# A four-layer decoder trunk on eight cores: hidden blocks taken two tiles at a time, and the squares of each root mean square summed before the ones-matmul

### What is the reference?

```python
# x (8, 2048, 1024) float32, 4 layers, mixers A, B, C, A
def rmsnorm(x, g):
    return x * rsqrt(mean(x * x, -1) + EPS) * g

def channel_mlp(h, w1, w2):                 # w1 (1024, 4096), w2 (4096, 1024)
    return square(relu(h @ w1)) @ w2

for i in range(4):
    h = rmsnorm(x, norm_mix[i])
    x = x + mixer[i % 3](h)                 # A: chunked gMLP gating, u and v of width 3072
                                            # B: pooling over windows of 2, 4, 8, 16
                                            # C: GLU, causal convolution of 31, layernorm, silu, linear
    x = x + channel_mlp(rmsnorm(x, norm_mlp[i]), w1[i], w2[i])
return rmsnorm(x, norm_final)
```

### What does the change do?

The matmul with ones runs once on a sum of eight squares that POOL makes with seven dependent additions, between its weight loads. The MLP takes units in fours: blocks 2q and 2q+1 with tiles 0 and 1, then with tiles 2 and 3. The root mean squares of tiles 0 and 1 move into the end of the mixer, those of tiles 2 and 3 come after the w1 parts of units 2 and 3. Those of the next layer's tiles 0 and 1 come after the w1 parts of units 29 and 30. The buffers of the scaled tiles are laid out anew, so that tiles 0 and 1 have memory that is free before the mixer's end. In mixer C the w1 parts of units 0 and 1 run between the output products, the layernorm's inverse root is Ln and Exp on ACT instead of a root on ACT and a reciprocal on DVE, the second output product goes chunk by chunk as the first did, and the first band weights are cleared and spread earlier.

```diff
+UNITS = [(2 * q + e, 2 * p + j) for q in range(4) for p in range(2) for e in range(2) for j in range(2)]
 # PE
     def pe_stat(pe, k):
         bk = pe_take(pe, ("stat", k))
-        for kc in range(KC):
-            pe.wait_ge(("sq", k, kc))
-            pe.e.matmul(bk[:], lhsT=onesm[:], rhs=sqb[slot(sq_ring, (k, kc))][:], start=(kc == 0), stop=(kc == 7))...
+        pe.wait_ge(("sum", k))
+        pe.e.matmul(bk[:], lhsT=onesm[:], rhs=sqb[slot(sq_ring, (k, 7))][:], start=True, stop=True)...
     def pe_mlp(pe, l):
-            fb, tt = divmod(i, NT)
-            if fb == 0:
-                pe_stat(pe, ("m", l, tt))
...
         for i in range(32):
-            if i + 1 < 32:
-                w1(i + 1)
-            if i > 28:
-                pe_after(pe, l, i - 29)
-            w2(i)
+            if first <= i + 1 < 32:          # first = 2 in the layer of mixer C, else 0
+                pe_w1(pe, l, i + 1)
+            if i in (1, 2):
+                pe_stat(pe, ("m", l, i + 1))
+            if i in (28, 29):
+                pe_after(pe, l, i - 28)
+            pe_w2(pe, l, i)                  # pe_after(pe, l, 2) after its dc 5 when i == 31
         pe_after(pe, l, 3)
 # mixer A, output product of tile tt
                 if dc == 1 and tt + 2 < NT and (l == 0 or tt):
                     pe_stat(pe, ("n", l, tt + 2))
+                if tt == 3 and dc in (1, 3):
+                    pe_stat(pe, ("m", l, dc // 2))
 # mixer C
-        back0()
-        for tt in (2, 3):
...
-            back(tt - 1)
+        back01(0)
+        moments(2)
+        back01(1)
+        pe_stat(pe, ("m", l, 0))
+        moments(3)
+        pe_w1(pe, l, 0)
+        back(2)
+        pe_stat(pe, ("m", l, 1))
+        pe_w1(pe, l, 1)
         back(3)
 # ACT
     def act_mlp(act, l):
...
         for i in range(32):
+            if first <= i + 1 < 32:
+                act_w1(act, l, i + 1)
+            if i in (1, 2):
+                act_prep(act, l, i + 1)      # eight squares, Ln, Exp
+            if i in (28, 29):
+                act_after(act, l, i - 28)
+        def ln_inv(tt):                      # mixer C; DVE's reciprocal goes
+            act.e.activation(out=c_rs[tt % 2], in_=c_rs[tt % 2], func=AF.Ln, ...)
+            act.e.activation(out=c_rs[tt % 2], in_=c_rs[tt % 2], func=AF.Exp, scale=-0.5)...
 # POOL
+    def sum_squares(pool, k):
+        for kc in range(1, KC):
+            s = sqb[slot(sq_ring, (k, kc))]
+            pool.wait_ge(("sq", k, kc))
...
+                pool.wait_ge(("part", k, kc - 1))
...
+            pool.e.tensor_tensor(out=s[:] if kc == 7 else sqsum[:], in0=sqb[slot(sq_ring, (k, 0))][:] if kc == 1 else sqsum[:], in1=s[:], op=ALU.add)...
     def pool_mlp(pool, l):
         for fb in range(8):
             load(pool, ("w1", l, fb), dram["m_w1"][l, fb])
+            if fb == 0:
+                if l == 2:
+                    sum_squares(pool, ("m", l, 0))
+                sum_squares(pool, ("m", l, 1))
+            if fb == 2:
+                sum_squares(pool, ("m", l, 2))
+                sum_squares(pool, ("m", l, 3))
             load(pool, ("w2", l, fb), dram["m_w2"][l, fb])
 # mixer A
                     load(pool, ("wo", l, tt, dp, h), w_out[dp, h])
+                    if (dp, h) == (3, 0):
+                        if tt == 3:
+                            sum_squares(pool, ("m", l, 0))
+                        elif tt < 2 and (l == 0 or tt):
+                            sum_squares(pool, ("n", l, tt + 2))
```

More of the change, by code:

```diff
@@ L220, in sb @@
         return stack.enter_context(nc.sbuf_tensor(name, list(shape), dt))
-    sem_names = ["x_in%d" % i for i in range(10)] + ["pv_in", "consts", "invc", "banks", "stat_mm", "squares", "log", "inv_root",
+    sem_names = ["x_in%d" % i for i in range(10)] + ["pv_in", "consts", "invc", "banks", "stat_mm", "squares", "presum", "log", "inv_root",
                  "inv", "h", "mh", "relu", "hidden", "x_sum", "brow", "v_bias", "masked", "wmb", "gain_bias", "gelu_v", "v_stat",
@@ L242, in build_program @@
     sqb = [sb(f"rsq{i}", (128, 512), BF16) for i in range(NSQ)]
+    sqsum = sb("sqsum", (128, 512), F32)
     sdb = [sb(f"rsd{i}", (128, 512), F32) for i in range(2)]
@@ L247, in build_program @@
     with ExitStack() as ph:
-        h_all = hTp + [sb(f"m_hT{i}", (128, KC, 512), BF16, ph) for i in (2, 3)]
+        m_rs01 = sb("m_rs01", (128, 2, 512), F32, ph)
         m_aT = [sb(f"m_aT{i}", (128, 4, 512), BF16, ph) for i in range(2)]
         m_rl = [sb(f"m_rl{i}", (128, 512), F32, ph) for i in range(2)]
-        m_rstd = sb("m_rstd", (128, NT, 512), F32, ph)
+        h_all = [sb(f"m_hT{i}", (128, KC, 512), BF16, ph) for i in range(2)] + hTp
+        m_rs23 = sb("m_rs23", (128, 2, 512), F32, ph)
+    m_rstd = [m_rs01[:, 0, :], m_rs01[:, 1, :], m_rs23[:, 0, :], m_rs23[:, 1, :]]
     with ExitStack() as ph:
@@ L283, in build_program @@
     c_yT = [c_reg[:, 16384 + dc * 2048:16384 + (dc + 1) * 2048].rearrange("p (b c) -> p b c", c=32) for dc in range(KC)]
-    c_acc = [c_reg[:, dc * 4096:(dc + 1) * 4096].bitcast(F32) for dc in range(KC)]
+    c_regf = c_reg[:].bitcast(F32)
+    c_low = c_regf[:, 0:8192].rearrange("p (t c s) -> p t c s", t=2, c=KC)
+    c_up = c_regf[:, 8192:16384].rearrange("p (c t s) -> p c t s", c=KC, t=2)
     c_rs = [c_y[:].rearrange("p a b -> p (a b)").bitcast(F32), c_rs1[:]]
@@ L288, in build_program @@
     c_cT = [h[:].rearrange("p a b -> p (a b)").bitcast(F32) for h in hTp]
+    mark_sum = [None]
     bank_ring, w_ring, sq_ring, sd_ring = Ring(8), Ring(NSLOT), Ring(NSQ), Ring(2)
@@ L303, in w_slot, with c_acc, mlp_free @@
         return s[:].rearrange("p (a b) -> p a b", a=a)
+    def c_acc(dc, tt):
+        return c_low[:, tt, dc, :] if tt < 2 else c_up[:, dc, tt - 2, :]
+    def mlp_free(l):
+        return {0: ("s", l, 3, 23), 1: ("pooled", 3, 0), 2: ("cent", 1, 7)}[l % 3]
     def before(l, mlp):
@@ L320, in pe_stat @@
         bk = pe_take(pe, ("stat", k))
-        for kc in range(KC):
-            pe.wait_ge(("sq", k, kc))
-            keys = [("sq_taken", k, kc)] + ([("stat", k)] if kc == 7 else [])
-            pe.e.matmul(bk[:], lhsT=onesm[:], rhs=sqb[slot(sq_ring, (k, kc))][:], start=(kc == 0), stop=(kc == 7)).then_inc(*up("stat_mm", *keys))
-    def pe_mlp(pe, l):
-        def w1(i):
-            fb, tt = divmod(i, NT)
-            if fb == 0:
-                pe_stat(pe, ("m", l, tt))
[L331 to L355, removed]
-        for i in range(32):
-            if i + 1 < 32:
-                w1(i + 1)
-            if i > 28:
-                pe_after(pe, l, i - 29)
-            w2(i)
@@ new lines, in pe_stat, with pe_w1 @@
+        pe.wait_ge(("sum", k))
+        pe.e.matmul(bk[:], lhsT=onesm[:], rhs=sqb[slot(sq_ring, (k, 7))][:], start=True, stop=True).then_inc(*up("stat_mm", ("sq_taken", k, 7), ("stat", k)))
+    def pe_w1(pe, l, i):
+        fb, tt = UNITS[i]
+        for fc in range(4):
+            bk = pe_take(pe, ("w1", l, i, fc))
+            pe.wait_ge(("w", "w1", l, fb))
+            pe.wait_ge(("mh", l, tt, 7))
+            w = w_slot(("w1", l, fb), 8)
+            for kc in range(KC):
+                mm = pe.e.matmul(bk[:], lhsT=w[:, kc, fc * 128:(fc + 1) * 128], rhs=h_all[tt][:, kc, :],
+                                 start=(kc == 0), stop=(kc == 7))
+            keys = [("w1", l, i, fc)] + ([("w_used", ("w1", l, fb))] if tt == 3 and fc == 3 else [])
+            mm.then_inc(*up("banks", *keys))
@@ new lines, in pe_w2 @@
+    def pe_w2(pe, l, i):
+        fb, tt = UNITS[i]
+        for dc in range(KC):
+            bk = pe_take(pe, ("w2", l, i, dc))
+            pe.wait_ge(("w", "w2", l, fb))
+            pe.wait_ge(("aT", l, i, 3))
+            w = w_slot(("w2", l, fb), 4)
+            for fc in range(4):
+                mm = pe.e.matmul(bk[:], lhsT=w[:, fc, dc * 128:(dc + 1) * 128], rhs=m_aT[i % 2][:, fc, :],
+                                 start=(fc == 0), stop=(fc == 3))
+            keys = [("w2", l, i, dc)] + ([("w_used", ("w2", l, fb))] if tt == 3 and dc == 7 else [])
+            mm.then_inc(*up("banks", *keys))
+            if i == 31 and dc == 5:
+                pe_after(pe, l, 2)
@@ L362, in pe_mlp @@
+    def pe_mlp(pe, l):
+        first = 2 if l == 2 else 0
+        if first == 0:
+            pe_w1(pe, l, 0)
+        for i in range(32):
+            if first <= i + 1 < 32:
[5 more added lines that the diff above has]
+            pe_w2(pe, l, i)
         pe_after(pe, l, 3)
@@ L379, in v_part @@
             for vp in range(6):
-                if tt == 0 and vp == 2:
+                if tt == 0 and vp == 3:
                     for half in range(2):
@@ L387, in v_part @@
                         tr.then_inc(*up("banks", ("tr", l, half)))
-                if tt == 0 and vp == 4:
+                if tt == 0 and vp == 5:
                     for half in range(2):
@@ L537, in stat, with back01 @@
                     *up("stat_mm", *keys))
-        def back0():
```

(199 more changed lines are left out.)

10 lines of the change are left out of this document (5 added, 5 removed).

### Where does the old version spend its time?

The page is one execution under the profiler, slowest core; times in us unless marked ns, Lnnn a source line. Parts: engine busy times, 40 slices in busy tenths (PEclk is TensorE's granted clock), DMA queues, the critical chain, the costliest instruction groups (busy, mean ns, idle before and its releaser), DMA issues.

```text
span 3553.9 us, 46198 instructions; the slowest of 8 cores (3547.7 to 3553.9 us)
## 1 busy us (share of the span) xinstructions
PE 3331.4 (94%) x15502; PEld 1532.5 (43%) x15812; DVE 2106.4 (59%) x3097; ACT 975.8 (27%) x1536; POOL 218.5 (6%) x317
## 2 busy tenths in 40 slices
PE   6899999999999899999986699999999999899997
PEld 2444444444434344444454234444444444344442
DVE  4656644665657565655566556565775574456565
ACT  2323222211133221112325431112432232311113
POOL 1011110000000000000021000000001101000000
PEclk9999999999999999999975799999999999999998
DMA  9888997121116612121014021111579788521202
GB/s 195 137 137 133 161 142 117 25 48 36 36 36 113 113 24 46 34 40 36 12 31 66 18 43 36 36 36 36 93 130 154 131 142 143 86 45 34 42 13 95
DMA packets 80049, 269.47 MB, mean 76 GB/s; under 512 B 4688, under 2 KB 6864, under 8 KB 79824
## 3 DMA queue, kind: packets, MB, share of 16 engines
q0 software_dynamic: 68704, 247.49, 42.0%
q1 hardware_dynamic: 11120, 19.01, 1.7%
HBM read 505.57 MB, written 8.39 MB: 145 GB/s over the span
## 4 chain that ended last, share of the span: by engine, by line
PE 87%; DVE 5%; issue 3%; ACT 3%; DMA 2%; DVEq 0%; ACTq 0%; POOL 0%; POOLq 0%; SPq 0%
PE bank L337 25%; PE bank L350 24%; PE bank L410 9%; PE bank L400 9%; PE bank L430 9%; PE bank L514 3%; PE bank L324 1%; PE bank L488 1%; PE bank L557 1%; ACT rsq L596 1%; PE bank L419 1%; DMA a_uT<-a_w_s 1%; DVE hTp L803 1%; DVE m_hT L837 1%; PE bank L527 1%
## 5 line engine op out<-in xcount | busy, mean ns | idle before, releaser
L810 DVE TENSOR_TENSOR xT<-bank,xT 128x512 f32<-128x512 f32 x1152 | 787.5, 690 | 413.6 <-PE bank L430 197.4
L350 PE MATMUL bank<-m_aT,ring 128*128 128x512 bf16 x4011 | 907.4, 381 | 4.5
L630 ACT ACTIVATE m_aT<-m_rl 128x512 bf16<-128x512 f32 x512 | 322.0, 630 | 1374.8 <-DVE m_rl L843 1374.8
L843 DVE SCALAR_TENSOR_TENSOR m_rl<-bank,m_rstd 128x512 f32<-128x512 f32 x512 | 353.8, 692 | 561.0 <-PE bank L337 556.7
L350 PEld LDWEIGHTS bank<-m_aT,ring 128*128 128x128 bf16 x4096 | 403.0, 98 | 488.3 <-issue 9.8
L337 PE MATMUL bank<-m_hT,ring 128*128 128x512 bf16 x2010 | 458.0, 384 | 16.3 <-DVE m_hT L837 12.9
L337 PE MATMUL bank<-hTp,ring 128*128 128x512 bf16 x2007 | 456.8, 383 | 9.8 <-DVE hTp L837 7.6
L410 PE MATMUL bank<-hTp,ring 128*128 128x512 bf16 x1493 | 356.5, 380 | 2.2
L400 PE MATMUL bank<-ring,hTp 128*128 128x512 bf16 x1504 | 336.2, 383 | 11.5 <-DVE hTp L803 7.3
L430 PE MATMUL bank<-a_uT,ring 128*128 128x512 bf16 x1504 | 332.0, 379 | 2.9 <-DMA ring<-a_w_out 1.2
L337 PEld LDWEIGHTS bank<-m_hT,ring 128*128 128x128 bf16 x2048 | 201.7, 99 | 263.1 <-issue 29.4
(11 more groups left out here) (111 smaller groups left out, 1892.5 us busy)
## 6 DMA issues: line engine op xcount, KB each, us to landing
ring<-a_w_in POOLq DMA_DIRECT2D x96, 1024.0 KB, 14.1
ring<-m_w POOLq DMA_DIRECT2D x64, 1024.0 KB, 8.9
ring<-a_w_out POOLq DMA_DIRECT2D x64, 768.0 KB, 9.3
ring<-b_w_in POOLq DMA_DIRECT2D x8, 1024.0 KB, 9.1
ring<-b_w_out POOLq DMA_DIRECT2D x8, 1024.0 KB, 9.0
out<-xT SPq DMA_DIRECT2D x16, 512.0 KB, 3.1
xT<-x SPq DMA_DIRECT2D x6, 1024.0 KB, 47.2
ring<-c_w_in POOLq DMA_DIRECT2D x4, 1024.0 KB, 8.7
```

Of the source, the lines that this page charges most:

```text
L350: mm = pe.e.matmul(bk[:], lhsT=w[:, fc, dc * 128:(dc + 1) * 128], rhs=m_aT[i % 2][:, fc, :], start=(fc == 0), stop=(fc == 3))
L630: act.e.activation(out=m_aT[i % 2][:, fc, :], in_=m_rl[fc % 2][:], func=AF.Square).then_inc(*up("hidden", ("aT", l, i, fc)))
L810: dve.e.tensor_tensor(out=xs(dc, tt), in0=bank(use)[:], in1=xs(dc, tt), op=ALU.add).then_inc(*up("x_sum", ("x", dc, tt, v), ("drained", use)))
L843: dve.e.scalar_tensor_tensor(out=m_rl[fc % 2][:], in0=bank(("w1", l, i, fc))[:], scalar=0.0, in1=m_rstd[:, tt, :], op0=ALU.max, op1=ALU.mu ...
```

### What were the times without the change?

| what | value |
|---|---|
| time, median of 3 runs | 3570.86 us (3557.4 to 3813.63) |
| profiled execution | 3555.4 us |
| its span | 3553.9 us |
| PE busy, share of the span | 3331.4 us, 94% |
| DVE busy | 2106.4 us, 59% |
| ACT busy | 975.8 us, 27% |
| POOL busy | 218.5 us, 6% |
| chain that ended last, by engine | PE 87%, DVE 5%, issue 3%, ACT 3%, DMA 2% |
| granted TensorE clock, mean of core 0 | 0.959 |

### What happened to the run time?

The kernel now needs 5.4% more time.

The changed kernel took 3752.82 us (median of 4 runs, 3746.19 to 3760.88) against 3564.21 us for the kernel before on the same chip: 1.0537 times as long, 95% interval 1.0493 to 1.0581. It is slower, by about 189 us.

A forecast was written before the change was run, and what follows sets the result against it. PE was taken to bound the kernel, busy for 3331.4 of 3553.9 us. Stats +92, clock +10, mixer C and filled waits -45, earlier MLP starts -20: 3557 became about 3594 us, range 3490 to 3670 in 8 cases of 10.

The forecast's parts named there:

- mechanism: At PE's stats straight behind w1 parts: stalls grow, as ACT squares only after that part's relu and seven POOL additions follow.
- sign: Whole kernel: slower, about 3594 us from 3557; slower by over 2% given 0.33, within 2% 0.50, faster 0.17.
- the term for the root mean squares: PE's 36 stats with their waits: 246 us after the change against 154 us before, 92 us more.
- A stall in the MLP: Stat behind a w1 part, start and end of each MLP: about 10.5 us from 6.3, sixteen of them 168 us.
- The seven in mixer A: Mixer A: POOL reaches seven sums only behind a load whose slot PE frees late, about 9 us each, 63 us.
- Some 15 us for the rest: The stats outside the sixteen MLP stalls and mixer A's seven: some 15 us of the 246 us.
- The clock: PE's clock after longer gaps: may take another 10 us.
- The gains: Mixer C's fewer reciprocals, filled waits and earlier convolution start give 45 us; MLP starts inside the mixers' ends about 20 us.
- The strongest way to a faster kernel: POOL adds at 0.6 us, stalls stay near 6 us, stats cost 148 us: 3486 us; faster by over 2% given 0.17.

### Why the prediction fell short: right in mechanism and sign, a fifth of the size

**Main cause.** The change made PE wait for GpSimd's sums. A root mean square needed eight matmuls that followed ScalarE's squares one by one; now PE's single matmul, in most cases at the same sort of place, straight behind a w1 part, waits for seven dependent additions of 1.15 to 1.4 us. On core 1, whose clock was not lowered in any of the traces compared here, the waits ahead of the matmuls with ones rose from 54.4 to 365.2 us, and these matmuls with the idle time ahead of them from 165.8 to 385.4 us. With only the eight matmuls put back, the changed kernel took 3514.57 us, 0.9876 times the kernel before, instead of 1.0537 times; with only the sums put into the kernel before, that took 1.0565 times as long. So the sums are the loss, and the rest of the change is a gain of 1.2% without them. With them the new order makes the loss larger: on core 1 the sums cost 208.2 us in the old order and 251.8 in the new one, where the root mean squares of tiles 2 and 3 wait for 12.2 us behind a w1 part and not for 5.0 behind a w2 part.

**The mechanism was foreseen.** The prediction said that the stalls do not go but grow, because ScalarE squares only after the relu of the w1 part ahead of the matmul, and that in mixer A GpSimd reaches its sums behind a load whose slot comes free just then. The traces show both: 16 waits of 11.9 to 12.5 us in the MLPs, seven of 11.1 us in mixer A. With PE's matmul set behind the next w2 part in the MLPs and three chunks later in mixer A, a wait of 12.16 us became 5.29 us, five of the seven in mixer A went, and core 5, whose clock was not lowered in either trace, fell from 3740.1 to 3548.6 us with all additions in place. What costs is thus the distance in PE's list between the work that frees the squares or the slot and the matmul that needs their sum, and not GpSimd's time as such.

**The step that failed is the size of the term for the root mean squares.** The prediction put the 36 root mean squares at 246 us after the change; they took 385.4. It put them at 154 us before, which leaves out part of the idle time; they took 165.8. So they cost 219.6 us more, where 92 had been forecast. Three parts of the 246 us were too small:

- A stall in the MLP was put at 10.5 us, 168 us for sixteen. With the matmul's 0.59 us they took 12.5 to 13.0 us, 202 us in all. An addition had been estimated at 1.1 us from a copy of 1024 columns in 1.06 us; it took 1.21 us in the mean, and in the timeline of the first such wait each of the middle ones starts 1.29 us after the one before, so that seven took 9.2 us and not 8.
- The seven in mixer A were put at 63 us and took 82 us: 8.9 us of additions each, behind 2.0 us in which GpSimd issues two weight loads.
- "Some 15 us for the rest" was the largest miss: the other thirteen took 101 us. Four waits of 6.64 us inside the last w2 part of each MLP, two of 12.6 and 13.1 us in mixer C, the first and the last root mean square of the kernel (21.0 us, its start included, and 10.8) had not been gone through one by one, although the same argument holds there: the sum ends some 10 us after the first square, and nothing as long lay between.

**The clock was put at 10 us; the slower matmuls cost 44 to 48 us.** After a wait of 12.16 us the granted clock is 0.83 over the next 7 us (0.50, the lower of its two levels, over the first 2), while PE is busy for all of them, and 1.00 over the 7 us behind that:

```profile
665.00:678.00 13.00, 0.84 (x4) 0.25 (x3) 5.65 (x9) 5.44 (x10) 8.31 (x7) 0.70 0.00 1
678.00:685.00 7.00, 7.00 (x28) 3.00 (x28) 3.75 (x6) 1.32 (x2) 0.00 (x0) 0.83 0.00 0
685.00:692.00 7.00, 7.00 (x35) 3.15 (x33) 3.48 (x6) 1.26 (x2) 0.00 (x0) 1.00 0.01 2
```

(Stretches of core 3 of the changed kernel; the second column is the length, the third PE's busy time and matmuls, the third from the right the granted clock.) The w2 part behind this wait takes 8.06 us from start to start and that behind the next wait 9.57, instead of 6.91: 1.2 and 2.7 us lost per wait. On core 1, PE's work other than the matmuls with ones is 48.3 us longer in the changed kernel than with the eight matmuls put back, where PE's gaps behind a w1 part are 2.25 us, and 43.9 us longer in the kernel before with the sums than without. From the kernel before to the changed one it grew by 34.8 us, since the rest of the change took 13.5 us from it. That the clock is the whole of this growth is argued from the two stretches and not shown.

**The gains were sized about right.** The prediction gave back 65 us for mixer C and the MLPs' earlier starts. Without the sums the changed kernel was 44 us faster than the kernel before by its slowest core and 58.3 us on core 1. How much of that is mixer C's and how much the earlier starts', no run shows.

**The strongest way to a faster kernel** was that an addition takes 0.6 us. It took twice that, so the time came out on the slow side; the range to 3670 us still leaned on stats at 246 us and ended below the measured 3752.82 us.

The sum with the measured sizes on core 1: +219.6 for the matmuls with ones and their waits, +34.8 for PE's other work, -60.9 for idle time elsewhere, 193.5 us in all. The prediction's was +92, +10, -65.

### What carries over to other kernels?

Work taken off the busiest engine is a gain only if its substitute ends before that engine needs the result: count, for each place where the result is used, what lies in the engine's list between the input's release and the use, and compare it with the whole chain of the substitute. Do that for every place, the seemingly harmless rest too; thirteen places waved through cost 86 us more than was allowed for them (the start of the kernel included). Count each wait of the busiest engine with the slower clock behind it.

### What did the runs show of the hardware?

GpSimd's 128x512 addition of a float32 and a bf16 operand took 1.15 us at least, and dependent ones follow at about 1.29 us. The Trainium skill, "GPSIMD Engine Reference", section 3.1, gives about 2.6 cycles per element for a two-input addition, and its section 1 a clock of 1.2 GHz; that would be an estimate of 512 x 2.6 / 1.2 = 1.11 us, and the trace agrees within 4%.

The additions also slow those of VectorE's instructions beside them that read only on-chip memory outside the matmul banks, and these slow the additions. On core 0 the scaled copies of 128x512 in two groups of 64 took 480 and 484 ns in the mean in the kernel before, 640 and 703 ns in the changed kernel, and 483 and 480 ns with the eight matmuls back; the products with two tensors as input went from 746 to 895 ns and back to 746. The residual additions, which read a bank, stayed at 690 to 691 ns in all of them. An addition beside the scaled copies took 1.40 us. The Trainium skill, "GPSIMD Engine Reference", section 1, says that GpSimd's interfaces to this memory are shared with VectorE, with contention where VectorE runs in a two-port mode or reads two such inputs; the trace agrees for the products, which read two such inputs, and in which mode the scaled copies ran no run here shows. In the first such wait of the MLPs (12.16 us, core 3), VectorE's longer instructions were not what PE waited for; the slowed addition was, and it cost 0.25 us of that wait.
